# Start-up order, table loads and the windowed-attention stage of layer 1 rearranged in an eight-core two-layer encoder step

### Which function is being tuned?

```python
def rmsnorm(x, g):
    y = x * lax.rsqrt(jnp.mean(x * x, axis=-1, keepdims=True) + EPS)
    return y * g

def sink_attend(q, k, v, sink, mask):              # layer 1, 64-frame chunks, window of 128
    s = jnp.einsum('...qkgd,...jkd->...kgqj', q, k) * (C_DH ** -0.5)
    s = jnp.where(mask, s, -jnp.inf)
    p = softmax(concatenate([s, sink], axis=-1))[..., :-1]
    return jnp.einsum('...kgqj,...jkd->...qkgd', p, v)

h = h + even_mixer(rmsnorm(h, norm_attn[0]))       # attention || pooling
h = h + conv_ffn(rmsnorm(h, norm_ffn[0]))          # silu(gate) * val, 2816 wide
h = h + odd_mixer(rmsnorm(h, norm_attn[1]))        # q, k, v -> sink_attend -> w_out
h = h + conv_ffn(rmsnorm(h, norm_ffn[1]))
y = rmsnorm(h, norm_final)
```

### What was edited?

It has four parts. (1) Start: only the first 32 columns of the parameters come first, then weight unit 0, then the input; ScalarE and VectorE split unit 0 before the input, and each quarter of the input before the squares of the quarter ahead of it; the masks' copy on VectorE goes behind; TensorE does 26 matmuls on constants that nobody reads. (2) ScalarE issues an activation of one element in four places, so that its function table is loaded there. (3) Layer 1's attention: the scores of steps 0 and 1 stand inside the last query unit, with VectorE's work on them between its query work; one query copy of ScalarE moves; VectorE's transpose eviction is the first thing in its step. (4) In the last four steps TensorE does the first half (k 0 to 3) of four units of the output projection, whose second halves follow after.

```diff
 # SyncE
-            sp.dma_start(par[:, :], io["par"]).then_inc(S("oddin"), 16)
+            sp.dma_start(par[:, 0:P_CW], io["par"][:, 0:P_CW]).then_inc(S("x_first"), 16)
+            weight(0)
             sp.dma_start(xraw[:, 0, 0:4], io["xt"][:, 0, 0:4]).then_inc(S("x_first"), 16)
-            weight(0)
...
                 sp.dma_start(xraw[:, q], io["xt"][:, q]).then_inc(S(f"x_in{q}"), 16)
+                if q == 2:
+                    sp.dma_start(par[:, P_CW:NPAR], io["par"][:, P_CW:NPAR]).then_inc(S("oddin"), 16)
 # ScalarE
+            def table_for(func):
+                nc.scalar.activation(unread[0:1, 0:1], epsT[0:1, 0:1], func)
...
-            act.wait_ge(S("oddin"), 16)
+            weights_to(0)
             x_hi(0, "x_first", 0, 4)
-            weights_to(0)
             x_hi(0, "x_in0", 4, KT)
             weights_to(1)
+            x_hi(1, "x_in1", 0, KT)
             squares(0)
-            x_hi(1, "x_in1", 0, KT)
+            x_hi(2, "x_in2", 0, KT)
             squares(1)
-            x_hi(2, "x_in2", 0, KT)
+            x_hi(3, "x_in3", 0, KT)
             squares(2)
-            x_hi(3, "x_in3", 0, KT)
+            weights_to(2)
             squares(3)
-            weights_to(2)
+            act.wait_ge(S("oddin"), 16)
...
+            table_for(ACT.Sqrt)
             so_square(A_H - 1)
             so_roots()
...
+            table_for(ACT.Sqrt)
             for k in range(KT):
                 square(1, k)
...
                 identity(xq[:, k, :], H[:, k, bass.ds(own, N1)], scale=col(P_NA1 + k)).then_inc(S("xq"), 1)
+            table_for(ACT.Exp)
...
-            for t in range(KT - 2):
+            for t in range(KT - 3):
                 query_hi(t)
...
+            query_hi(KT - 3)
             for q in range(O_N + 5):
...
             ffn(1)
+            table_for(ACT.Sqrt)
 # VectorE
-            dve.wait_ge(S("oddin"), 16)
+            weights_to(0)
+            dve.wait_ge(S("x_first"), 32)
             x_lo(0, 0, 4)
-            weights_to(0)
             x_lo(0, 4, KT)
             weights_to(1)
+            x_lo(1)
             square_sums(0)
+            x_lo(2)
+            square_sums(1)
+            x_lo(3)
+            square_sums(2)
+            weights_to(2)
+            square_sums(3)
             dve.wait_ge(S("mask_in"), 32)
             nc.vector.tensor_copy(masks[:, :], mstage[:, :]).then_inc(S("mask"), 1)
-            x_lo(1)
-            square_sums(1)
-            x_lo(2)
-            square_sums(2)
-            x_lo(3)
-            square_sums(3)
-            weights_to(2)
...
+            def soft(q):
+                if 4 <= q < O_N + 4 and q % 2:
+                    i = q - 4
+                    dve.wait_ge(S("o_tr"), i + 1)
+                    if i >= 2:
+                        dve.wait_ge(S("o_pv"), i - 1)
+                    nc.vector.tensor_copy(PT[:, 1].rearrange("p b r -> p (b r)"), PS[:, 5, :]).then_inc(S("o_tev_v"), 1)
+                if q < O_N:
+                    dve.wait_ge(S("o_s"), q + 1)
+                    nc.vector.tensor_reduce(m2[:, q % 2, :], PS[:, q % 3, :].rearrange("p (j n) -> p j n", j=2), AX_X, ALU.max,
+                                            negate=True).then_inc(S("o_m"), 1)
...
+                if t >= 6:
+                    soft(t - 6)
                 if t >= 2:
                     query1_lo(t - 2)
             query1_sin(KT - 1)
-            for q in range(O_N + 4):
...
-                if q < 2:
-                    query1_lo(KT - 2 + q)
+            query1_lo(KT - 2)
+            for q in range(2, O_N + 4):
+                soft(q)
+                if q == 2:
+                    query1_lo(KT - 1)
 # TensorE
+            def half32(n, dst, src, half):
+                i = n - SPLIT
+                pe.wait_ge(S(f"f_in{i % NB}"), 16 * (i // NB + 1))
+                w = wbig[:, RING[i % NB][0]].rearrange("p (k c) -> p k c", c=P)
+                for k in range(4 * half, 4 * half + 4):
+                    last = nc.tensor.matmul(dst, w[:, k], src(k), start=k == 0, stop=k == KT - 1, skip_group_check=True)
+                if half:
+                    last.then_inc(S("w_used"), 1)
...
             pe.wait_ge(S("c_ones"), 1)
+            for _ in range(SPARE0):          # SPARE0 = 26
+                nc.tensor.matmul(PS[:, 7, 0:P], ones[:, :], ones[:, :], start=True, stop=True)
...
+                    elif m < 4:
+                        half32(u0 + m, PS[:, m, 0:N1], lambda k: y2[:, k, O_PAD:NQ1], 1)
                     else:
                         unit32(u0 + m, PS[:, m % 4, 0:N1], y2[:, :, O_PAD:NQ1])
...
+            def window_scores(q):            # the waits and four matmuls of score step q, as before
...
+                    if t == KT - 1 and k in (2, 6):
+                        window_scores(k // 4)
...
-            for q in range(O_N + 4):
+            query_swap(KT - 1)
+            for q in range(2, O_N + 4):
                 if q < O_N:
...
+                    window_scores(q)
...
+                if q >= O_N:
+                    m = (q - O_N + 3) % 4
+                    pe.wait_ge(S("o_hi"), O_N // 2 + 1)
+                    pe.wait_ge(S("o_e"), min(q - 3, O_N))
+                    half32(UO1 + m, PS[:, m, 0:N1], lambda k: y2[:, k, O_PAD:NQ1], 0)
             out_projection(1)
```

More of the change, by code:

```diff
@@ L266, in build @@
         ident, ones, swap = new("ident", [P, P]), new("ones", [P, P]), new("swap", [P, P])
-        epsT = new("epsT", [P, 1])
+        epsT, unread = new("epsT", [P, 1]), new("unread", [P, 1])
         masks = new("masks", [P, MASKS], BF16)
@@ L330, in build @@
         RB_AT = [3, 4, 6]
+        SPARE0 = 26
         STAT = 7
@@ L616, in x_hi @@
             def x_hi(q, name, first, end):
-                act.wait_ge(S(name), 16)
+                act.wait_ge(S(name), 32 if name == "x_first" else 16)
                 for k in range(first, end):
@@ L989, in inverse @@
                 nc.vector.reciprocal(rstd0[:, cols], rstd0[:, cols]).then_inc(S("rb0"), 1)
-            dve.wait_ge(S("oddin"), 16)
+            weights_to(0)
+            dve.wait_ge(S("x_first"), 32)
             x_lo(0, 0, 4)
-            weights_to(0)
             x_lo(0, 4, KT)
             weights_to(1)
+            x_lo(1)
             square_sums(0)
+            x_lo(2)
[4 more added lines that the diff above has]
+            square_sums(3)
             dve.wait_ge(S("mask_in"), 32)
             nc.vector.tensor_copy(masks[:, :], mstage[:, :]).then_inc(S("mask"), 1)
-            x_lo(1)
-            square_sums(1)
-            x_lo(2)
-            square_sums(2)
-            x_lo(3)
-            square_sums(3)
-            weights_to(2)
+            dve.wait_ge(S("oddin"), 16)
+            dve.wait_ge(S("mask"), 1)
             for q in range(4):
@@ L1320, in query1_sin @@
                     .then_inc(S("q_sin"), 1)
+            def soft(q):
[9 more added lines that the diff above has]
+                                            negate=True).then_inc(S("o_m"), 1)
+                    dve.wait_ge(S("o_m"), 3 * q + 1)
+                    tt(nm2[:, q % 2, :], m2[:, q % 2, :], by_group(nsink, q), ALU.min).then_inc(S("o_m"), 1)
+                if 1 <= q <= O_N:
+                    dve.wait_ge(S("o_e"), q)
+                    tt(den2[:, (q - 1) % 2, :], sum2[:, (q - 1) % 2, :], es2[:, (q - 1) % 2, :], ALU.add).then_inc(S("o_den"), 1)
+                if q < O_N:
+                    dve.wait_ge(S("o_m"), 3 * q + 2)
+                    tt(snk2[:, q % 2, :], by_group(sinkb, q), nm2[:, q % 2, :], ALU.add).then_inc(S("o_m"), 1)
+                if 1 <= q <= O_N:
+                    i = q - 1
+                    dve.wait_ge(S("o_den"), i + 1)
+                    if i >= 2:
+                        dve.wait_ge(S("o_norm"), i - 1)
+                    nc.vector.reciprocal(rd2[:, i % 2, :], den2[:, i % 2, :]).then_inc(S("o_rd"), 1)
             def key1_lo(g):
@@ L1738, in query_swap @@
                                  skip_group_check=True).then_inc(S("q_perm"), 1)
+            own = [nc.s_assert_within(pe.value_load(shift[0:1, 1 + v:2 + v]), 2, 2 + 3 * CHUNK,
+                                      skip_runtime_bounds_check_because="the host lays out 2 to 194") for v in range(O_V)]
+            def window_scores(q):
+                g_last = O_STEPS[q][1][0]
+                if q == 0:
+                    pe.wait_ge(S("kd_lo"), 3)
+                    pe.wait_ge(S("k1_hi"), 6)
+                    pe.wait_ge(S("q2_mask"), 1)
+                if q == 1:
+                    pe.wait_ge(S("v1_ev"), 3)
+                pe.wait_ge(S("q2_lo"), 8 * g_last + 8)
+                pe.wait_ge(S("q2_beside"), 8 * g_last + 8)
+                if q == 2:
+                    pe.wait_ge(S("q_sin"), 5)
+                if q >= 3:
+                    pe.wait_ge(S("o_e"), q - 2)
+                for j, (g, f) in enumerate(O_STEPS[q]):
+                    dst = PS[:, q % 3, O_W * j:O_W * j + O_W]
+                    k0 = own[O_SHARE[f]]
```

(11 more changed lines are left out.)

### What did one profiled run look like?

One profiled execution on the slowest core, in us unless ns is written; L12 is line 12 of the kernel. 1 busy time (PEld: TensorE's weight loads), 2 busy tenths in 40 slices (PEclk: granted clock), 3 DMA queues, 4 the chain that ended last, 5 costly groups with the idle time before them and its releaser, 6 DMA issues.

```text
span 746.3 us, 14049 instructions; the slowest of 8 cores (739.9 to 746.3 us)
## 1 busy us (share of the span) xinstructions
PE 675.0 (90%) x4570; PEld 636.4 (85%) x4570; DVE 457.9 (61%) x925; ACT 341.6 (46%) x710; POOL 126.8 (17%) x164
## 2 busy tenths in 40 slices
PE   3799999858889999989999999999976799999995
PEld 3788879746778899989999999998965699999995
DVE  3882214778763758797787887888575215444444
ACT  5664326656753646344444355445635334222222
POOL 2276305668300010010000000000043100000000
PEclk9899999988989999999999999999995899999998
DMA  8933223221231344345433444334960078888800
GB/s 263 242 100 111 66 54 129 85 79 29 57 100 57 98 153 154 114 142 156 141 119 129 163 142 170 142 142 149 314 227 7 1 232 274 284 275 287 275 16 36
DMA packets 28887, 106.56 MB, mean 143 GB/s; under 512 B 3568, under 2 KB 3760, under 8 KB 28304
## 3 DMA queue, kind: packets, MB, share of 16 engines
q1 hardware_dynamic: 26976, 98.83, 40.8%
q0 software_dynamic: 1840, 6.83, 3.4%
HBM read 101.65 MB, written 2.49 MB: 140 GB/s over the span
## 4 chain that ended last, share of the span: by engine, by line
PE 62%; DVE 16%; issue 8%; POOL 5%; ACT 5%; DMA 2%; DVEq 0%; ACTq 0%; SPq 0%; POOLq 0%
PE PS L1405 25%; PE PS L1426 15%; PE PS L1483 6%; DVE wlo L956 6%; PE PS L1707 6%; DVE conv L959 4%; PE PS L1599 2%; DMA wraw<-w 2%; ACT whi L613 1%; POOL pooled L421 1%; POOL wsum L421 1%; PE PS L1649 1%; DVE v1T L956 1%; PE PS L1805 1%; PE PS L1524 1%
## 5 line engine op out<-in xcount | busy, mean ns | idle before, releaser
L956 DVE TENSOR_TENSOR wlo<-wraw,whi 128x1024 fp32r<-128x1024 f32 x90 | 111.5, 1250 | 41.8 <-ACT whi L613 41.8
L1405 PE MATMUL PS<-xhi,whi 128*128 128x322 f32 x368 | 116.4, 316 | 0.0
L1405 PE MATMUL PS<-xhi,wlo 128*128 128x322 f32 x368 | 114.5, 311 | 0.0
L1405 PE MATMUL PS<-xlo,whi 128*128 128x322 f32 x368 | 114.3, 311 | 0.0
L613 ACT CAST whi<-wraw 128x1024 fp32r<-128x1024 f32 x92 | 94.1, 1043 | 23.9 <-PEq L1488 10.7
L1426 PE MATMUL PS<-x,wbig 128*128 128x140 f32 x704 | 87.5, 283 | 0.0
L1426 PEld LDWEIGHTS PS<-x,wbig 128*128 128x128 f32 x704 | 85.4, 190 | 0.0
L1405 PEld LDWEIGHTS PS<-xlo,whi 128*128 128x128 f32 x368 | 69.9, 190 | 0.4
L1405 PEld LDWEIGHTS PS<-xhi,whi 128*128 128x128 f32 x368 | 69.3, 188 | 0.4
L1405 PEld LDWEIGHTS PS<-xhi,wlo 128*128 128x128 f32 x368 | 69.7, 189 | 0.0
L1405 PE MATMUL PS<-nhi,whi 128*128 128x256 f32 (+3 forms) x160 | 53.7, 335 | 16.6 <-DVE wlo L956 12.3
(11 more groups left out here) (241 smaller groups left out, 1411.1 us busy)
## 6 DMA issues: line engine op xcount, KB each, us to landing
wraw<-w SPq DMA_DIRECT2D x92, 512.0 KB, 3.8
wbig<-w SPq DMA_DIRECT2D x82, 512.0 KB, 5.1
xraw<-xt SPq DMA_DIRECT2D x3, 1024.0 KB, 16.0
whi<-whi SPq DMA_DIRECT2D x6, 256.0 KB, 3.4
resid<-xf POOLq DMA_DIRECT2D x1, 1288.0 KB, 9.2
xraw<-xt SPq DMA_DIRECT2D x2, 512.0 KB, 7.2
out_v<-values POOLq DMA_DIRECT2D x1, 768.0 KB, 7.1
invc<-invc POOLq DMA_DIRECT2D x1, 644.0 KB, 4.3
```

What stands on the lines that cost most here:

```text
L956: return nc.vector.tensor_tensor(dst, a, b, op)
L1405: last = nc.tensor.matmul(dst, w, x, start=start and i == 0, stop=stop and i == 2, skip_group_check=check)
```

### What were the times without the change?

| | |
|---|---|
| median of 3 runs (lowest, highest) | 756.08 us (747.29, 801.55) |
| the profiled execution: time; span of its slowest core | 747.89 us; 746.3 us |
| spans of the eight cores | 739.9 to 746.3 us |
| mean granted TensorE clock of the slowest core | 0.956 |
| busy: PE, DVE, ACT, POOL | 675.0 us (90%), 457.9 (61%), 341.6 (46%), 126.8 (17%) |
| 0 to 11.6 us: PE busy; DMA share | 0.00 us; 0.82 |
| 11.6 to 23.8 us: PE busy; granted clock | 7.79 us; 0.93 |
| 23.8 to 46.5 us: PE busy; granted clock | 22.66 us; 0.89 |
| 554.5 to 568.9 us (first score steps): PE busy; granted clock | 6.20 us; 0.74 |
| 568.9 to 594.0 us (the other steps): PE busy; granted clock | 18.68 us; 0.67 |
| 594.0 to 612.0 us (output projection of layer 1): PE busy; granted clock | 17.98 us; 1.00 |

### What was predicted before the run?

TensorE was taken to bound the kernel nearly everywhere, with time to win only where it waits or runs at the low clock. Start 5, tables 2.8 and attention 7 made 15 us off 747.9, so 733; predicted 734 us, between 727 and 744.

### What happened to the run time?

New time over old: 0.9665, so faster.

| | before | after |
|---|---|---|
| median (lowest, highest) | 751.68 us (747.05, 801.55), 4 runs | 724.89 us (723.38, 726.94), 4 runs |
| profiled execution: time; span of its slowest core | 747.89; 746.3 us (core 4) | 724.30; 722.8 us (core 0) |
| spans of the eight cores | 739.9 to 746.3 us | 719.8 to 722.8 us |

The ratio is 0.9665, with a 95% interval of 0.9577 to 0.9753: faster, by 3.4%.

What follows compares the result with a forecast made beforehand.

Steps and rivals of the forecast that it cites:

- the evictions ... lose the reduction ahead of them; I count 3 us: Layer 1's attention: VectorE's evictions, for which TensorE waited 5.6 us three times, no longer stand behind a reduction; 3 us.
- the drain is at the low clock: Layer 1's attention: half units fill idle time in the drain, but TensorE is at the low clock there; 1 us.
- Early scores: Layer 1's attention: step 3's scores, which waited 2.8 us, come 3 to 4 us sooner.
- half units: Drain of layer 1's attention: they fill TensorE's idle time there, at the low clock; 1 us.
- the gain lasts: 5 us: Start: second quarter begins some 3 us sooner, most of its first 24 matmuls run at 2.4 GHz for another 2.4 us.
- together 2.8 us: Table loads: the final root's 1.28 us goes whole; those at layer 0's heads and layer 1's first norm give 1.5 us.
- The one at the first exponential: Table load of 1.28 us ahead of layer 1's first exponential: goes away whole, counted with the attention.
- the attention term: Layer 1's attention: earlier scores 3 to 4 us, VectorE's evictions 3 us, half units 1 us; together 7 us.

### Why the kernel is 3.4% faster, and where the prediction was wrong

The kernel went from 747.9 to 724.3 us in the profiled executions (medians 751.7 and 724.9); forecast were 734 us with a range of 727 to 744, at even odds of more or less than 2%. Direction and places were right, the size was not, and the measured time lies under the range.

**Main cause.** Over half of the gain comes from the attention stage of layer 1: between its first query matmul and the last matmul of its output projection it took 74.0 and 76.4 us before, and 61.8 and 61.9 us after, on the cores 0 and 4. With the old attention put back alone the kernel took 736.7 us instead of 724.9. The largest part is one line's place: VectorE's eviction of the transposes, first in its step and not last. Alone in the old attention it took the kernel from 736.7 to 729.3 us (7.5 us); taken out of the changed kernel alone it cost 6.9 us (731.8 us).

**The step that failed: "the evictions ... lose the reduction ahead of them; I count 3 us".** The sum took the 5.6 us that TensorE waited for these evictions as the most there was, and halved it. But the eviction stood in a loop: values, next scores, their maximum, the denominator of the step before, eviction, values. It delayed the scores behind it as well, and with them the exponentials and all that follows from them. With only the eviction moved out of the loop, the stretch from the first to the last values fell from 24.1 to 16.1 us on core 4, by 8.0 us, where the list of waits had 5.2 us for the eviction in that kernel. The granted clock in the stage rose as well, from 0.82 to 0.90 by this edit alone. How much of the 7.5 us came by way of the clock was not separated.

**The clock in the attention.** The prediction put no term on it, beyond a remark that the drain is at the low clock. The granted clock in the stage rose from 0.84 to 0.94 on core 4. By itself the clock is worth 3 to 4 us in the old attention: spare matmuls put into its waits raised it to 0.98, made the stage 3.2 and 4.1 us shorter on cores 0 and 4, and took the kernel from 736.7 to 733.5 us. So the clock is taken for the lesser part, and the waits of one engine for another for most of the 11.8 us; what the clock gives once the loop is open was not measured. The Trainium skill's page "TensorE: Matmul & The Clock Gate" (section "What's actually happening") puts it that the default state is throttled and activity releases it; by that rule the edits that take waits away raise the clock too, and the trace agrees: 0.82 with the old attention, 0.90 with its eviction moved.

**Early scores and half units.** These two terms came out as forecast. The scores were to come 3 to 4 us sooner; putting them back behind the query units cost 3.7 us (728.6 us), or 3.0 us where the half units are left out too (729.3 less 726.3 us). TensorE now stands 5.2 us for the first normalised exponentials, where it stood 4.1 us before. The half units were counted as 1 us and are worth 0.7 to 1.4 (726.3 us without them). The single query copy of ScalarE that the diff moves changes nothing: in program order it stands at the same place as before. So of the terms of the attention the eviction alone was far off, 3 us forecast and 6.9 to 7.5 measured.

**The start: "the gain lasts: 5 us".** Right in its mechanism. On core 4 the second quarter's first matmul came at 21.09 instead of 23.84 us, and its first 24 matmuls ran at 2.4 GHz instead of 1.2, in 3.1 instead of 5.3 us; the sums of squares end 4.5 us sooner (42.5 instead of 47.0 us). The very first matmul did not come sooner: 12.50 instead of 11.65 us, since the input now lands behind weight unit 0. How much of that holds to the end of layer 0's attention differs by core, from 0.3 to 6.5 us, 3.6 on average, as the low clock in that stage falls otherwise on each: on core 6, where 0.3 us are left, its granted clock went from 0.96 to 0.93, on core 3, where 6.5 us came of it, from 0.94 to 0.95. That the spare matmuls carry the clock's part of the start was not tested by itself.

**Table loads: "together 2.8 us".** About 2.2 us: 1.1 in the stretch behind the attention of layer 1, which holds the final root, and 1.1 in that of layer 0's output projection, where TensorE's wait of 0.8 us for the roots of the heads is gone; nothing shows at layer 1's first norm. The one at the first exponential, counted with the attention, gave 0.7 and 2.2 us there. Each took 1283 ns in the trace. The Trainium skill's page "ScalarE: Activation LUTs" (section "What ACT_TABLE_LOAD costs") has 1283 ns for the load too, and a further 1380 ns for a drain; here, with the load moved away from the final root, the time from TensorE's last sum to VectorE's reciprocal fell from 1.84 to 0.56 us, by 1.28 us, so no second part shows.

**A term that the prediction did not have: 2.2 us in layer 0's ConvFFN, which no edit touches.** Both kernels wait 2.1 us there at the same place, for the same addition, and all of the 2.2 us lies behind that wait (from its end to the first query matmul of layer 1, 202.2 us before and 200.0 after, on core 4). Before, the clock fell to the low level behind it, on all eight cores; after, on none. On core 4, before and then after (start us, us, instruction, idle before):

```profile
331.76 0.39 PE L1405 MATMUL PS<-hhi,whi 128*128 128x320 f32 x1 [2.08 <-DVE resid L956]
...
333.06 0.47 PE L1405 MATMUL PS<-hlo,whi 128*128 128x320 f32 x1
```

```profile
325.70 0.39 PE L1427 MATMUL PS<-hhi,whi 128*128 128x320 f32 x1 [2.08 <-DVE resid L969]
...
327.10 0.31 PE L1427 MATMUL PS<-hhi,whi 128*128 128x320 f32 x1
```

The matmuls are the same, 0.47 us each in the records before and 0.31 after. The traces of the seven further kernels with the new start, each with another attention, show the same wait and no low clock behind it, on all 56 cores. The kernel before was traced once. The time since the program's start does not explain it by itself either: before, the wait ended between 326.6 and 331.8 us, and on eight of those 56 cores it ended between 326.6 and 327.7 us and the clock stayed high. So the gain came with the new start and tables, but the prediction had no reason for it; the cause is open, and that it fell in the kernel's favour was luck.

**The sum.** On core 4: start and layer 0's attention 5.0 us (5 forecast), tables 2.2 (2.8), attention 14.5 (7), ConvFFN 2.2 (none). On core 0 the attention gave 12.2 us. On core 4 the attention term is 7.5 of the 9 us that were missed. The spread of the cores narrowed too, from 6.4 to 3.0 us: the slowest core gained more (23.5 us from slowest to slowest) than the fastest of before (17.1), and a forecast from the slowest core's trace has to say which part of its length is that core's own.

### What carries over to other kernels?

When engines hand small tiles round in a software pipeline, look at what stands ahead of each eviction in its engine's list: one whose input is long done should stand ahead of work that waits for this step, since behind it the eviction ties the engines into a loop. A wait in such a loop is no upper bound on what its removal gives: here the waits came to 5.2 us and the edit gave 7.5. Estimate from the period of the loop, taken over all its steps (3.0 us from values to values with the eviction last, 24.1 us over eight steps; 2.0 us, 16.1 over eight, with it first), and not from the time that one engine waited. Ahead of rewriting anything to keep TensorE's clock up, measure what the clock is worth by spare matmuls placed only in measured waits; here it was 3 to 4 us, where all the edits gave 11.8.

### What did the runs show of the hardware?

- The granted clock can be raised to 0.98 over a stage of 70 us with waits in it by spare matmuls alone. With 37 of them at six places where TensorE had waited the kernel gained 3.3 us; with some at the head of every step it gained 0.8 us, at the same clock.
- The same 2.1 us wait in the middle of dense matmuls was followed by the low clock on eight of eight cores in the kernel before, and on none of 64 cores in the eight kernels with the new start. What makes the difference is open.
- 52 records of spare 128x128 matmuls at the start took 8.60 us (1.54 to 10.14 us). Matmuls of the input began 2.4 us later at the high clock, yet the granted clock of 11.6 to 19.5 us was 0.78 for all that: the spare work bridges the start only in part.
